# Where the sample blocks of a feed-forward layer stand, and which pair's product GpSimd forms, in a decoder layer on eight cores

## The chip, the cores and the metric

The kernel runs on the 8 cores of one Trainium2 chip. Every core works on its own prompt sequence and on its own share of the sample sequences; no core waits for another. The time is the device time in microseconds (us) of the slowest core. Six units of a core matter: TensorE (PE), VectorE (DVE), ScalarE (ACT), GpSimd (POOL), SyncE (SP, which here only issues DMAs), and the 16 DMA engines. Each of the five engines has an instruction stream of its own, written out by hand in the kernel, and runs it strictly in order; semaphores tie the streams together.

## What is computed

One layer of a decoder. Phase 1 is a token mixer (two recurrences, HGRN2 and retention), phase 2 a convolutional feed-forward network (FFN), which is where most of the change lies:

```
h = rmsnorm(x);  x = x + token_mix(h)            # phase 1: w_in, two recurrences, w_out
h = rmsnorm(x)
up = h @ w_up                                    # 1024 -> 5632 (u half and g half)
ext = concat([buf, up], axis=1)
c = conv_b + sum(ext[:, j:j+nt] * conv_w[j] for j in range(3))   # over positions
u, g = split(c)
x = x + (silu(g) * u) @ w_down                   # 2816 -> 1024
y = rmsnorm(x)
```

A prompt has 2048 tokens and starts from zero state; the 128 sample sequences have 8 tokens each and bring their states along (two recurrent ones and two rows for the convolution).

## The kernel before

A core has 17 tiles of 128 tokens: 16 of its prompt and one of its 16 sample sequences. Phase 1 goes tile by tile: a hand-interleaved start for the first three steps, then a loop `for i in range(3, 17)`, in which the sample sequences' states are worked on one unit at a time (`so`, `su` on PE, `load_sin` on SP). What is left of the last tiles (`tail(c)`) is done within the first FFN supertile.

The FFN goes in four supertiles (`s` = 0 to 3) of four prompt tiles (512 tokens) each. A supertile first does its **up** part, 22 pairs `c` of up-projection blocks; a pair is block `f` = 44s+2c (the gate half) and block f+1 (the u half). One block passes through

1. PE: 8 matmuls into one of four PSUM banks (L1233),
2. ACT: `cc[f % 4]` = bank times the last conv weight plus the bias (L1562), and a two-column copy `carry` (L1567),
3. DVE: the two other conv terms, added into `cc` in place (L1915, L1918; the second one's end is called the conv's end below),
4. POOL, in s = 1 to 3: two columns from the supertile before are added (L804, semaphore `p_cv`).

For a pair ACT then forms `sgl` = silu of the gate block (L1532) and POOL the product `actT[:, c]` = `cc` of the u block times `sgl` (L823, semaphore `p_act`). There are four `cc` buffers, so two pairs: ACT may write block 2c+1 of pair c only when the product of pair c-2 has been formed (it waits for `p_act`), and block 2c when the silu of pair c-2 has been. PE may start a block when the conv of the fourth block before it has ended.

Then comes the **down** part: `for n in DOWN[s]`, two halves of 512 columns each, and for each half 22 matmuls with `actT[:, c]` (L1208), so 176 for four prompt tiles. The first half needs all the 22 products in order of c.

The sample tile's up blocks (44 of 128 columns: PE L1248, ACT L1581 and L1584, DVE L1927 and L1930, POOL L828, semaphore `p_cvs`) stand behind prompt pairs: `sample_ft(s, c)` says which block `q` stands behind pair c. Two sample blocks make one product on DVE (L1893, function `products`), for which DVE waits for `p_cvs`. DVE also forms one output row block `yx` (L1900) behind pair 1.

The weights: `w_in` and `w_out` come in at the start through POOL's queue; the FFN's `Wfi` overwrites the regions of `w_in` once the last tile has used them, `Wfo` follows in five loads, the last one issued by POOL in `tail(17)`, once the store of `h2s` has landed.

Of the kernel before, what the change touches and what calls it, by code (L numbers as in the profile page):

```python
# [48 lines left out]
def build_program():  # L49
# [306 lines left out]
    with contextlib.ExitStack() as stack:  # L356
# [49 lines left out]
        def sync(e):  # L406
# [48 lines left out]
            e.wait_ge(l_win[GA], 16)  # L455
            load_sin(1)
            e.wait_ge(l_win[GB], 16)
# [38 lines left out]
            e.wait_ge(o_s, 16 * 8)  # L496
            e.dma_start(out=wnf[:], in_=wnf_d).then_inc(l_wnf, 16)
# [67 lines left out]
        def pool(e):  # L565
# [44 lines left out]
            e.memset(qz[1][:], 0.0).then_inc(p_init, 1)  # L610

# [76 lines left out]
            for i in range(3, 17):  # L688
# [98 lines left out]

            for s in range(4):
# [5 lines left out]
                for c in range(22):  # L794
# [53 lines left out]
        def tensor(e):  # L848
# [282 lines left out]
            Pgb(1)  # L1131
            so(0)
# [3 lines left out]
            su(1, 2)  # L1136
            Pqk(2)
            T1(3)
            PkT(2)
            for i in range(3, 17):  # L1140
# [20 lines left out]
                Pgb(i)  # L1161
# [888 lines left out]
```

## Time and profile before

| | us |
|---|---|
| median of 3 runs | 948.85 (948.46 to 950.84) |
| the profiled execution, its own time | 952.32 |
| its span on the slowest core (core 6) | 950.6 |
| spans of the eight cores | 943.0 to 950.6 |
| PE busy on core 6 | 881.3 (93%) |
| DVE, ACT, POOL busy | 627.3, 505.0, 375.8 |

The stages on core 6: start until 135.5 us, loop of phase 1 until 421.1, then for s = 0 to 3 the up parts from 421.1, 561.8, 687.8 and 810.9, and the down parts from 517.7, 650.1, 773.2 and 896.3. The busy times say that PE is the engine to watch nearly everywhere; they don't say which chain of the other engines PE would wait for if that chain grew. For that the spacing of the single instructions within a stage has to be read. The profiled execution took 1.7 us more than its slowest span and 3.5 us more than the median.

### The profile page before, as it was taken

Reading aid. Unit: us, or ns where it says so; the run is one execution under the profiler, and the core shown is the slowest. Engines: PE = TensorE matmul, PEld = TensorE weight load, DVE = VectorE, ACT = ScalarE, POOL = GpSimd, SP = SyncE. Lnnn points to the kernel's source line nnn. Section 1 sums busy time; section 2 is a strip of 40 time slices with the busy share of each in tenths; the row PEclk is TensorE's granted clock in tenths of the full one; section 3 lists DMA queues with packets and bytes.
Section 4 is the critical chain, followed back from the end, with each engine's and each line's share of the span. In section 5 each row is a group of like instructions: output and inputs, shape, how many; then the busy total and the mean of one; then the engine's idle time right before and its main releaser. Section 6 shows DMA issues by size and latency. Waiting matters only on the chain.

```text
span 950.6 us, 20209 instructions; the slowest of 8 cores (943.0 to 950.6 us)
## 1 busy us (share of the span) xinstructions
PE 881.3 (93%) x5939; PEld 476.1 (50%) x5992; DVE 627.3 (66%) x1089; ACT 505.0 (53%) x1139; POOL 375.8 (40%) x728
## 2 busy tenths in 40 slices
PE   3987899999999999998999899999999999999997
PEld 2654566556656555554444344444444444444443
DVE  1856566767676767677777248885288872788822
ACT  3335666666676766657665125664166641566511
POOL 5015455555444444464543124443044430344401
PEclk9998999999999999999999899999999999999999
DMA  8998343222332233279999431001220011300012
GB/s 178 166 179 161 109 121 112 94 105 106 105 105 105 105 105 105 92 154 163 189 198 191 121 119 51 7 7 46 88 95 7 7 51 68 113 10 4 6 45 110
DMA packets 33208, 92.83 MB, mean 98 GB/s; under 512 B 3536, under 2 KB 9936, under 8 KB 33104
## 3 DMA queue, kind: packets, MB, share of 16 engines
q1 hardware_dynamic: 25776, 63.77, 19.5%
q0 software_dynamic: 7328, 27.79, 18.5%
q8 instruction: 52, 0.85, 0.4%
q14 instruction: 52, 0.43, 0.2%
HBM read 88.68 MB, written 30.65 MB: 126 GB/s over the span
## 4 chain that ended last, share of the span: by engine, by line
PE 41%; DVE 17%; issue 12%; ACT 12%; DMA 10%; POOL 5%; ACTq 1%; DVEq 1%; POOLq 0%; SPq 0%
PE ps L1208 16%; PE ps L888 10%; PE ps L1233 8%; DMA RA_win<-w_in 5%; DVE cc L1915 5%; DVE cc L1918 4%; ACT cc L1562 3%; ACT og L1384 2%; DVE Pc L1654 2%; DVE G L1644 2%; DVE S L1736 2%; PE ps L1066 1%; DMA Wfo<-w_fo 1%; ACT og L1382 1%; ACT ccS L1581 1%
## 5 line engine op out<-in xcount | busy, mean ns | idle before, releaser
L1233 PE MATMUL ps<-h2T,RA_wfi 128*128 128x512 bf16 x1280 | 287.3, 379 | 7.1 <-DVE cc L1918 7.1
L1233 PEld LDWEIGHTS ps<-h2T,RA_wfi 128*128 128x128 bf16 x1280 | 121.7, 98 | 152.1 <-issue 14.9
L888 PE MATMUL ps<-RA_win,hT 128*128 128x512 bf16 x783 | 182.5, 383 | 5.6 <-DMA RA_win<-w_in 3.7
L1208 PE MATMUL ps<-Wfo,actT 128*128 128x512 bf16 x688 | 154.0, 384 | 4.3 <-DMA Wfo<-w_fo 3.3
L1915 DVE SCALAR_TENSOR_TENSOR cc<-ps,convw,cc 128x511 f32<-128x511 f32 x176 | 131.2, 745 | 32.3 <-ACT carry L1567 30.4
L1918 DVE SCALAR_TENSOR_TENSOR cc<-ps,convw,cc 128x510 f32<-128x510 f32 x176 | 131.8, 749 | 19.0 <-DVE cc L1915 0.9
L1562 ACT ACTIVATE cc<-ps,convw 128x512 f32<-128x512 f32 x176 | 132.9, 778 | 20.2 <-PE ps L1233 14.7
L823 POOL TENSOR_TENSOR actT<-cc,sgl 128x512 bf16<-128x512 f32 x88 | 103.0, 1172 | 57.2 <-DVE cc L1918 46.8
L888 PEld LDWEIGHTS ps<-RA_win,hT 128*128 128x128 bf16 x816 | 77.8, 99 | 87.6 <-issue 8.0
L1532 ACT ACTIVATE sgl<-cc 128x512 bf16<-128x512 f32 x88 | 55.4, 630 | 120.8 <-POOL cc L804 101.3
L1208 PEld LDWEIGHTS ps<-Wfo,actT 128*128 128x128 bf16 x704 | 69.5, 99 | 88.1 <-issue 7.3
L1946 DVE TENSOR_TENSOR X<-ps,X 128x512 f32<-128x512 f32 x34 | 23.2, 691 | 111.5 <-PE ps L1208 111.5
L1601 ACT ACTIVATE xj<-X 128x1024 bf16<-128x1024 f32 x16 | 16.9, 1057 | 125.8 <-DVE X L1946 125.8
L804 POOL TENSOR_TENSOR cc<-cc,hl 128x2 f32<-128x2 f32 x132 | 25.7, 195 | 131.3 <-DVE cc L1918 131.3
L1066 PE MATMUL ps<-RA_wout,ogT 128*128 128x512 bf16 x269 | 62.7, 386 | 2.6 <-DMA RA_wout<-w_out 2.4
L1729 DVE TENSOR_TENSOR scm<-ps,cbf 128x1024 bf16<-128x1024 f32 x16 | 19.6, 1224 | 62.5 <-PE ps L1003 62.5
L751 POOL TENSOR_SCALAR st<-st 128x1 f32<-128x1 f32 x16 | 3.0, 190 | 126.1 <-ACT xj L1601 126.1
L1066 PEld LDWEIGHTS ps<-RA_wout,ogT 128*128 128x128 bf16 x272 | 26.7, 99 | 36.5 <-issue 7.6
L869 PE MATMUL ps<-hT,RA_win 128*128 128x128 bf16 x544 | 35.1, 227 | 2.4 <-DVE hT L1615 1.5
L614 POOL TENSOR_SCALAR st<-st 128x1 f32<-128x1 f32 x14 | 2.8, 197 | 84.6 <-ACT xn L1294 84.6
L869 PEld LDWEIGHTS ps<-hT,RA_win 128*128 128x128 bf16 x544 | 33.2, 102 | 2.8 <-issue 2.8
L621 POOL TENSOR_SCALAR st<-st 128x1 f32<-128x1 f32 x17 | 4.8, 282 | 72.3 <-ACT xn L1401 72.1
(186 smaller groups left out, 1359.9 us busy)
## 6 DMA issues: line engine op xcount, KB each, us to landing
RA_wfi<-w_fi POOLq DMA_DIRECT2D x10, 1024.0 KB, 19.8
X<-x SPq DMA_DIRECT2D x18, 512.0 KB, 3.9
x1s<-X SPq DMA_DIRECT2D x17, 512.0 KB, 3.1
X<-x1s SPq DMA_DIRECT2D x17, 512.0 KB, 3.2
RA_win<-w_in POOLq DMA_DIRECT2D x8, 1024.0 KB, 26.3
Sin<-ss SPq DMA_DIRECT2D x16, 512.0 KB, 5.1
nss<-Sin SPq DMA_DIRECT2D x16, 512.0 KB, 3.5
y<-X SPq DMA_DIRECT2D x16, 512.0 KB, 2.6
```

The lines of the kernel that those rows point to most:

```text
L804: e.tensor_tensor(out=cv[:, 0:2], in0=cv[:, 0:2], in1=hl[:, gft, :], op=ALU.add).then_inc(p_cv, 1)
L823: e.tensor_tensor(out=actT[:, c, :], in0=cc[f % 4][:], in1=sgl[j % 2][:], op=ALU.mult).then_inc(p_act, 1)
L869: ins = e.matmul(quarter(fbank(i), h), lhsT=Win[:, FA, k, h * 128:(h + 1) * 128], rhs=hT[i % 3][:, k, :], start=k == 0, stop=k == 7)
L888: ins = e.matmul(bank(bk), lhsT=hT[i % 3][:, k, :], rhs=Win[:, m, k, :], start=k == 0, stop=k == 7)
L1066: ins = e.matmul(bank(ybank(k) + hf), lhsT=ogT[:, j, :], rhs=Wout[:, hf, j, :], start=j == 0, stop=j == 7)
L1208: return e.matmul(bank(dbank(nd)), lhsT=lhs, rhs=Wfo[:, c, hf * 512:(hf + 1) * 512], start=c == 0, stop=c == 21)
L1233: ins = e.matmul(bank(f % 4), lhsT=w, rhs=h2T[:, :, k, :], start=k == 0, stop=k == 7)
L1532: e.activation(out=sgl[j % 2][:], in_=cc[f % 4][:], func=AF.Silu).then_inc(a_sgl, 1)
L1562: e.activation(out=cv[:], in_=up, func=AF.Identity, scale=convw[:, 88 + gft:89 + gft], bias=convw[:, 132 + gft:133 + gft]).then_inc(a_cv, 1)
L1915: k = own.mark(e.scalar_tensor_tensor(out=cv[:, 1:512], in0=up[:, 0:511], scalar=w1, in1=cv[:, 1:512], op0=ALU.mult, op1=ALU.add))
L1918: e.scalar_tensor_tensor(out=cv[:, 2:512], in0=up[:, 0:510], scalar=w0, in1=cv[:, 2:512], op0=ALU.mult, op1=ALU.add).then_inc(d_cv, 1)
L1946: e.tensor_tensor(out=Xh, in0=bank(dbank(nd)), in1=Xh, op=ALU.add).then_inc(d_dn, 1)
```

## The change

Seven edits, of which the first three lie in the FFN:

- **The sample blocks.** `sample_ft` puts one behind each of the 44 pairs of s = 1 and s = 2 and none in s = 3; before, two of every three pairs of s = 1, 2, 3 had one (15, 15 and 14 blocks). The sample product follows in each odd pair, right behind that pair's own sample block; before, in the pair without a sample block.
- **The silu one block later.** ACT forms the silu of pair c-1 behind the first block of pair c, and the last one behind the loop.
- **The product one pair later.** POOL forms the product of pair c-1 in pair c, behind the two-column adds of both blocks of pair c and ahead of the sample block's add; the last product comes behind the loop. In s = 0, where there are no such adds, it comes behind `tail(c-1)`.
- **Wout.** Its DMAs are issued at the front of POOL's work, behind those of `w_in`; before, POOL waited there until the last piece of `w_in` had landed. `rsx(3)` goes ahead of `rp(2)`.
- **SP.** The second sample state `load_sin(1)` is issued after the last piece of `w_in` (GB) instead of after the one before it; the three residual loads at the end of s = 0 wait for the last `Wfo` piece, and the load of `wnf` goes behind them.
- **Regions of Wfi.** The pieces go to the regions of `w_in` in another order (`wreg`), with the matching waits; the loads stand at the same places.
- **Small moves in phase 1** on PE, ACT and DVE: `T1(3)`, `hTx(3)`, `sqx(3)`, `xnx(3)` earlier in the start, `Po` ahead of `su`, `PkT` ahead of `Pga`, `ktx` ahead of `gax` in the loop.

```diff
     def sample_ft(st_, c):
         n = 22 * (st_ - 1) + c
-        return 2 * (n // 3) + n % 3 if n >= 0 and n % 3 < 2 else -1
+        return n if 0 <= n < 44 else -1
     def sample_pair(st_, c):
         n = 22 * (st_ - 1) + c
-        return n // 3 if n >= 0 and n % 3 == 2 else -1
+        return n // 2 if 0 <= n < 44 and n % 2 else -1
...
-            e.wait_ge(l_win[GA], 16)
+            e.wait_ge(l_win[GB], 16)
             load_sin(1)
-            e.wait_ge(l_win[GB], 16)
             load_sin(2)
...
+            e.wait_ge(l_wfo[4], 16)
             for r in range(3):
                 load_r(r)
...
             rp(0)
-            e.wait_ge(l_win[GB], 16)
-            for hf in range(2):
-                e.dma_start(out=Wout[:, hf].rearrange("p k n -> p (k n)"), in_=w_out_d[:, hf * 4096:(hf + 1) * 4096],
-                            max_dma_last_dim=8192).then_inc(l_wout[hf], 16)
+            rsx(3)
             rp(2)
-            rsx(3)
             mvp(0)
...
-                    e.tensor_tensor(out=actT[:, c, :], in0=cc[f % 4][:], in1=sgl[j % 2][:], op=ALU.mult).then_inc(p_act, 1)
+                    if c > 0:
+                        product(s, c - 1)
                     if q >= 0:
                         cv3 = ccS[q % 4][:].rearrange("p (j t) -> p j t", t=8)
...
                     if s == 0:
                         tail(c)
+                product(s, 21)
...
-                        if f % 2 == 1:
-                            silu(f - 1)
+                        if part == 1 and c > 0:
+                            silu(f - 2)
```

**In the FFN on POOL.** `cc_45` to `cc_48` are the four conv buffers in the order of the blocks: 45 and 46 are a pair's gate and u block, 47 and 48 the next pair's; `ccS` are sample blocks. Before, in the second supertile, two pairs and the sample blocks behind them:

```order
L804 TENSOR_TENSOR cc_45_92<-cc_45_92,hl_51_98 128x2 [waits d_cv]
L804 TENSOR_TENSOR cc_46_93<-cc_46_93,hl_51_98 128x2 [waits d_cv]
L823 TENSOR_TENSOR actT_43_90<-cc_46_93,sgl_49_96 128x512 [waits a_sgl,p_cv]
L828 TENSOR_TENSOR ccS_74_123<-ccS_74_123,HS_81_130 128x16x2 [waits p_hs,d_cvs]
L804 TENSOR_TENSOR cc_47_94<-cc_47_94,hl_51_98 128x2 [waits d_cv]
L804 TENSOR_TENSOR cc_48_95<-cc_48_95,hl_51_98 128x2 [waits d_cv]
L823 TENSOR_TENSOR actT_43_90<-cc_48_95,sgl_50_97 128x512 [waits a_sgl,p_cv]
L828 TENSOR_TENSOR ccS_75_124<-ccS_75_124,HS_81_130 128x16x2 [waits p_hs,d_cvs]
```

After, POOL in the same supertile:

```order
L832 TENSOR_TENSOR cc_45_92<-cc_45_92,hl_51_98 128x2 [waits d_cv]
L832 TENSOR_TENSOR cc_46_93<-cc_46_93,hl_51_98 128x2 [waits d_cv]
L814 TENSOR_TENSOR actT_43_90<-cc_48_95,sgl_50_97 128x512 [waits a_sgl,p_cv]
L840 TENSOR_TENSOR ccS_74_123<-ccS_74_123,HS_81_130 128x16x2 [waits p_hs,d_cvs]
L832 TENSOR_TENSOR cc_47_94<-cc_47_94,hl_51_98 128x2 [waits d_cv]
L832 TENSOR_TENSOR cc_48_95<-cc_48_95,hl_51_98 128x2 [waits d_cv]
L814 TENSOR_TENSOR actT_43_90<-cc_46_93,sgl_49_96 128x512 [waits a_sgl,p_cv]
L840 TENSOR_TENSOR ccS_75_124<-ccS_75_124,HS_81_130 128x16x2 [waits p_hs,d_cvs]
```

The product behind the adds of blocks 45 and 46 now reads block 48, that of the pair before, so block 48 stays occupied until the conv of block 46 has ended.

**In the FFN on DVE.** The same supertile; L1915 and L1918 are a prompt block's conv, L1927 and L1930 a sample block's, L1893 is the sample product. Before:

```order
L1927 SCALAR_TENSOR_TENSOR ccS_75_124<-ps,convw_7_49,ccS_75_124 128x16x7 [waits a_cvs,a_ncs]
L1930 SCALAR_TENSOR_TENSOR ccS_75_124<-ps,convw_7_49,ccS_75_124 128x16x6 [waits own_d]
L1915 SCALAR_TENSOR_TENSOR cc_45_92<-ps,convw_7_49,cc_45_92 128x511 [waits a_cv,a_cy]
L1918 SCALAR_TENSOR_TENSOR cc_45_92<-ps,convw_7_49,cc_45_92 128x510 [waits own_d]
L1915 SCALAR_TENSOR_TENSOR cc_46_93<-ps,convw_7_49,cc_46_93 128x511 [waits a_cv,a_cy]
L1918 SCALAR_TENSOR_TENSOR cc_46_93<-ps,convw_7_49,cc_46_93 128x510 [waits own_d]
L1893 TENSOR_TENSOR actS_44_91<-ccS_75_124,sglS_78_127 128x128 [waits a_sgs,p_cvs]
```

After, DVE (the lines moved by 14):

```order
L1929 SCALAR_TENSOR_TENSOR cc_47_94<-ps,convw_7_49,cc_47_94 128x511 [waits a_cv,a_cy]
L1932 SCALAR_TENSOR_TENSOR cc_47_94<-ps,convw_7_49,cc_47_94 128x510 [waits own_d]
L1929 SCALAR_TENSOR_TENSOR cc_48_95<-ps,convw_7_49,cc_48_95 128x511 [waits a_cv,a_cy]
L1932 SCALAR_TENSOR_TENSOR cc_48_95<-ps,convw_7_49,cc_48_95 128x510 [waits own_d]
L1941 SCALAR_TENSOR_TENSOR ccS_75_124<-ps,convw_7_49,ccS_75_124 128x16x7 [waits a_cvs,a_ncs]
L1944 SCALAR_TENSOR_TENSOR ccS_75_124<-ps,convw_7_49,ccS_75_124 128x16x6 [waits own_d]
L1907 TENSOR_TENSOR actS_44_91<-ccS_75_124,sglS_78_127 128x128 [waits a_sgs,p_cvs]
```

The sample product came a whole pair behind the second sample block's conv; now it is the very next instruction, and the next prompt conv stands behind it.

**At the start on POOL.** `rt` is the rotary intermediate, `st` the norm's statistics, `pw` those of the gates. Before:

```order
L681 DMA RA_wout_69<-w_out 128x2x2048 [waits l_win7]
L681 DMA RA_wout_69<-w_out 128x2x2048
L632 TENSOR_TENSOR qtok_33_80<-rt_31_78,rt_32_79 128x512 [waits d_rope,t_qk,t_u]
L633 TENSOR_TENSOR ktok_54_101<-rt_31_78,rt_32_79 128x512
L614 TENSOR_SCALAR st_10_52<-st_10_52 128x1 [waits a_sq]
L617 TENSOR_TENSOR st_10_52<-st_10_52,cst_9_51 128x1 [waits own_p]
```

After, POOL from `ktok` of the step before on:

```order
L642 TENSOR_TENSOR ktok_55_102<-rt_31_78,rt_32_79 128x512
L623 TENSOR_SCALAR st_10_52<-st_10_52 128x1 [waits a_sq]
L626 TENSOR_TENSOR st_10_52<-st_10_52,cst_9_51 128x1 [waits own_p]
L641 TENSOR_TENSOR qtok_33_80<-rt_31_78,rt_32_79 128x512 [waits d_rope,t_qk,t_u]
L642 TENSOR_TENSOR ktok_54_101<-rt_31_78,rt_32_79 128x512
L653 TENSOR_TENSOR pw_19_61<-mv_16_58 128x8 [waits d_mv]
```

The wait for the last piece of `w_in` is gone from POOL's stream.

## Rows read from the trace of the kernel before

**Rows 1.** Windows, core 6: stretch, length, busy of five engines, granted clock, DMA share, GB/s.
```profile
517.70:561.75 44.05, 40.38 (x172) 17.86 (x175) 11.54 (x15) 6.90 (x14) 6.95 (x11) 0.92 0.46 138
561.75:650.05 88.30, 84.42 (x473) 40.90 (x473) 74.40 (x120) 51.80 (x140) 40.21 (x92) 1.00 0.08 30
650.05:687.82 37.77, 37.61 (x172) 17.11 (x175) 12.10 (x18) 6.80 (x15) 5.40 (x13) 1.00 0.23 84
687.82:773.17 85.35, 83.85 (x473) 41.01 (x473) 73.20 (x119) 51.76 (x139) 39.66 (x91) 1.00 0.10 32
810.94:896.34 85.40, 83.66 (x466) 40.45 (x465) 73.34 (x119) 51.76 (x139) 38.93 (x87) 1.00 0.09 30
```
**Rows 2.** The page's costliest groups: line, tiles, form, count | busy, mean ns | idle before, releaser.
```profile
L1233 PE MATMUL ps<-h2T,RA_wfi 128*128 128x512 bf16 x1280 | 287.3, 379 | 7.1 <-DVE cc L1918 7.1
...
L1532 ACT ACTIVATE sgl<-cc 128x512 bf16<-128x512 f32 x88 | 55.4, 630 | 120.8 <-POOL cc L804 101.3
```
**Rows 3.** Timeline of POOL, third supertile: start, length, engine, line, tiles, [idle before].
```profile
731.41 1.16 POOL L823 TENSOR_TENSOR actT<-cc,sgl 128x512 bf16<-128x512 f32 x1
732.52 0.25 POOL L828 TENSOR_TENSOR ccS<-ccS,HS 128x32 f32<-128x32 f32 x1
...
735.06 0.20 POOL L804 TENSOR_TENSOR cc<-cc,hl 128x2 f32<-128x2 f32 x1 [1.32 <-DVE cc L1918]
```
**Rows 4.** Timeline of DVE, the same stretch.
```profile
732.66 0.75 DVE L1918 SCALAR_TENSOR_TENSOR cc<-ps,convw,cc 128x510 f32<-128x510 f32 x1
733.32 0.74 DVE L1915 SCALAR_TENSOR_TENSOR cc<-ps,convw,cc 128x511 f32<-128x511 f32 x1
734.17 0.75 DVE L1918 SCALAR_TENSOR_TENSOR cc<-ps,convw,cc 128x510 f32<-128x510 f32 x1
734.89 0.29 DVE L1893 TENSOR_TENSOR actS<-ccS,sglS 128x128 bf16<-128x128 f32 x1
735.56 0.75 DVE L1915 SCALAR_TENSOR_TENSOR cc<-ps,convw,cc 128x511 f32<-128x511 f32 x1 [0.37 <-ACT carry L1567]
```
**Rows 5.** Timeline of ACT, the same stretch.
```profile
734.63 0.76 ACT L1562 ACTIVATE cc<-ps,convw 128x512 f32<-128x512 f32 x1
735.29 0.16 ACT L1567 ACTIVATE carry<-ps 128x2 f32<-128x2 f32 x1
```
**Rows 6.** Timeline of POOL, end of the first supertile.
```profile
517.04 0.81 POOL L578 DMA_DIRECT2D Wfo<-w_fo  x1 [7.21 <-DMA h2s<-h2st]
517.87 2.28 POOL L823 TENSOR_TENSOR actT<-cc,sgl 128x512 bf16<-128x512 f32 x2
```
**Rows 7.** Timeline of ACT, end of the first supertile.
```profile
519.14 0.78 ACT L1562 ACTIVATE cc<-ps,convw 128x512 f32<-128x512 f32 x1 [4.18 <-POOL actT L823]
```
**Rows 8.** Waits of PE, 420 to 620: what for, us in total, times, longest.
```profile
PE ps L1208 <- DMA Wfo<-w_fo: 3.3, 1, 3.3
```
**Rows 9.** Timeline of PE, start of the second supertile.
```profile
565.21 0.61 PE L1248 MATMUL ps<-h2S,W 128*128 128x128 bf16 x8
565.65 3.62 PE L1233 MATMUL ps<-h2T,W 128*128 128x512 bf16 x16
```
**Rows 10.** Timeline of DVE, start of the second supertile: its second conv.
```profile
567.33 0.75 DVE L1918 SCALAR_TENSOR_TENSOR cc<-ps,convw,cc 128x510 f32<-128x510 f32 x1
```
**Rows 11.** Timeline of all engines around one `yx`, third supertile.
```profile
698.16 1.30 DVE L1900 SCALAR_TENSOR_TENSOR X<-X,st,wnf 128x1024 f32<-128x1024 f32 x1
...
698.53 1.95 POOL L823 TENSOR_TENSOR actT<-cc,sgl 128x512 bf16<-128x512 f32 x1
```
**Rows 12.** Waits of PE, 56 to 130 (the start).
```profile
PE ps L1083 <- ACT Sinb L1418: 2.6, 2, 2.1
PE ps L1066 <- DMA RA_wout<-w_out: 2.4, 1, 2.4
PE ps L1052 <- DVE og L1755: 2.1, 1, 2.1
```
**Rows 13.** Timeline of POOL, the start.
```profile
67.87 1.46 POOL L681 DMA_DIRECT2D RA_wout<-w_out  x2 [19.13 <-DMA RA_win<-w_in]
```
**Rows 14.** Waits of PE, 135.5 to 397.8 (the loop of phase 1).
```profile
PE ps L1099 <- DVE S L1736: 6.7, 11, 0.8
```

More of the change, by code:

```diff
@@ L524, in load_r @@
                 e.dma_start(out=X[XS2[r % 3]][:], in_=x1_d[n]).then_inc(l_r[r % 3], 16)
+            e.wait_ge(l_wfo[4], 16)
             for r in range(3):
                 load_r(r)
+            e.wait_ge(o_s, 16 * 8)
+            e.dma_start(out=wnf[:], in_=wnf_d).then_inc(l_wnf, 16)
             r = 0
             for s in range(4):
-                for q in ((), range(3), range(3, 7), range(7, 11))[s]:
+                for q in ((), range(5), range(5, 11), ())[s]:
                     store_sc(q)
@@ L610, in pool @@
             e.memset(qz[1][:], 0.0).then_inc(p_init, 1)
+            for hf in range(2):
+                e.dma_start(out=Wout[:, hf].rearrange("p k n -> p (k n)"), in_=w_out_d[:, hf * 4096:(hf + 1) * 4096],
+                            max_dma_last_dim=8192).then_inc(l_wout[hf], 16)
             def rsx(i):
@@ L713, in pool @@
                 if i == 16:
-                    for m, t in ((VA, t_va), (VB, t_vb), (GA, t_ga), (GB, t_gb)):
+                    for p, t in ((4, t_va), (5, t_vb), (6, t_gb), (7, t_ga)):
                         e.wait_ge(t, 17)
-                        load_wfi(m)
+                        load_wfi(p)
             def tail(c):
@@ L786, in older, with product @@
                 e.tensor_tensor(out=h0, in0=h0, in1=HS1[:], op=ALU.add).then_inc(p_hs, 1)
+            def product(s, c):
+                f = 44 * s + 2 * c + 1
+                j = f // 2
+                e.wait_ge(a_sgl, j + 1)
+                if s > 0:
+                    e.wait_ge(p_cv, f - 43)
+                else:
+                    e.wait_ge(d_cv, f + 1)
+                if f == 1:
+                    e.wait_ge(t_ga, 17)
+                    e.wait_ge(t_qk, n_qk(16))
+                    e.wait_ge(t_us, 32)
+                    e.wait_ge(d_kT, 17)
+                if f == 39:
+                    e.wait_ge(o_sin[0], 16 * n_sin(0))
+                    e.wait_ge(o_sin[1], 16 * n_sin(1))
+                if c == 0 and s > 0:
+                    e.wait_ge(t_dn, 2 * sum(len(DOWN[x]) for x in range(s)))
+                e.tensor_tensor(out=actT[:, c, :], in0=cc[f % 4][:], in1=sgl[j % 2][:], op=ALU.mult).then_inc(p_act, 1)
             for s in range(4):
@@ L1131, in tensor @@
             Pgb(1)
+            T1(3)
             so(0)
@@ L1231, in tensor @@
                         for k in range(8):
-                            w = W01[:, c, k, part, :] if c < 2 else Wfi[:, c - 2, k, part, :]
+                            w = W01[:, c, k, part, :] if c < 2 else Wfi[:, 2 * wreg(c // 2 - 1) + c % 2, k, part, :]
                             ins = e.matmul(bank(f % 4), lhsT=w, rhs=h2T[:, :, k, :], start=k == 0, stop=k == 7)
@@ L1246, in tensor @@
                         for k in range(8):
-                            w = W01[:, cS, k, pS, :] if cS < 2 else Wfi[:, cS - 2, k, pS, :]
+                            w = W01[:, cS, k, pS, :] if cS < 2 else Wfi[:, 2 * wreg(cS // 2 - 1) + cS % 2, k, pS, :]
                             ins = e.matmul(quarter(bk, 0), lhsT=w, rhs=h2S[:, k, :], start=k == 0, stop=k == 7)
@@ L1589, in scalar @@
                         tail(c)
+                silu(44 * s + 42)
                 for n in DOWN[s]:
```

51 lines of the change are left out of this document (18 added, 33 removed).

## The prediction

> **What bounds the kernel now.** I read the windows by stage first. In the FFN's up parts PE is busy 84.42 of 88.30 us, 83.85 of 85.35 and 83.66 of 85.40, at clock 1.00 [rows 1]. All of PE's waits ahead of up blocks come to 7.1 us, all for a conv on DVE [rows 2]. So at most 7 us are to be had there, and the question turns round: does the new order give PE more to wait for? The busy shares don't tell that, because the engines behind PE form a ring through the four conv buffers. It is to be read in the timelines, from one instruction's start to the next one's. The page's longest wait of a FFN group, 101.3 us of ACT's silu for POOL's two-column add [rows 2], is idle time of an engine that is not the bound; filling it is worth nothing by itself.
>
> PE's own cost: 176 down matmuls take 37.77 us [rows 1], so 0.2146 each. A pair of up blocks, 16 of the same shape, takes 3.43, a sample block 0.44 (565.21 to 565.65) [rows 9]. A pair with its sample block takes 3.87.
>
> **The product one pair later: a ring through all four engines.** ACT may write the u block of pair c only when the product of pair c-2 has been formed. Before, POOL formed that behind the adds of pair c-2, two pairs ahead. Now it does so behind the adds of pair c-1. From the conv's end of one u block to the next one's:
> - conv's end (734.92) to the add's start 735.06: 0.14; the add 0.20; the product 1.16 [rows 3, 4];
> - product's end to ACT's `cc`: 519.14 against 517.87 + 1.16, 0.11 [rows 6, 7];
> - `cc` and `carry`, 734.63 to 735.45: 0.82, and 0.11 until DVE starts [rows 4, 5];
> - the conv, 733.32 to 734.92: 1.60 [rows 4].
>
> The sum is 4.14 us a pair. PE needs 3.87 with a sample block, 3.43 without: the ring sets the pace. The silu one block later costs nothing beside it, since ACT forms it while the ring waits for POOL.
>
> **The sample product behind its own block.** In every odd pair of s = 1, 2 DVE now waits for the sample block's add, which on POOL stands behind the product; DVE's next prompt conv is queued behind that wait, and PE waits for the conv. From the odd pair's last conv: 0.14 + 0.20 to the product, 1.11 to the sample add's start and 0.25 for it [rows 3], a handover of 0.11, 0.30 for the sample product until the next conv may start (735.19, from 734.89), 1.51 from one conv's start to the next one's (0.85 + 0.66), 1.60 for the second [rows 4]: 5.22 us. Before, this wait had a whole pair of cover. Two pairs take 4.14 + 5.22 = 9.36, PE needs 7.74.
>
> **The two FFN edits, stage by stage.** Times from a supertile's start. In s = 1 the first pair's last conv ends at 6.3 (568.08 against 561.75) [rows 1, 10], the second's at PE's pace at 10.2. The third comes 5.22 + 1.30 later, since `yx` (1.30 [rows 11]) stands between: 16.7. Then 10 steps of 4.14 and 9 of 5.22 follow: 105.1 for the last. The product of pair 20 is formed only behind that: 0.14 + 0.20 + 1.16 + 0.11 make 106.7. By then PE has done the first 20 down matmuls, 4.3 us, and waits: its last up block started behind the conv of pair 19, 9.36 before, so it sits idle for 9.36 + 1.61 - 1.7 (that block) - 0.44 - 4.3 = 4.5 us. The 156 matmuls left take 33.5, and the 22nd waits once more for the sample add and the last product, 0.25 + 1.16 - 0.21 = 1.2. The end is at 141.4. Before, up and down took 88.30 + 37.77 = 126.1 in s = 1 and, with the same down part, 123.1 in s = 2 [rows 1]: **+15.3 and +18.3**. In s = 3 no sample block is left, so all steps are 4.14: 9.8 for the second pair, 4.14 + 0.3 for the one with `yx`, 19 more, 92.9; pair 20's product at 94.5, where PE reached it at 85.40 + 4.3 = 89.7; with 0.95 for the last product **+5.7**. The 14 sample blocks that leave s = 3 (6.2 us of PE) are in this: PE has become the waiting engine there, so their going gains nothing. Together +39.3. The steps are sums of handovers, each good to about 0.1 us a pair: 63 steps make this 33 to 45.
>
> **The clock behind these waits.** After the wait of 3.3 us for `Wfo` [rows 8] the down part of s = 0 ran at clock 0.92 and PE was busy for 40.38 us instead of 37.61 [rows 1]: 2.8 us. The three new waits ahead of down parts are 3.9 to 4.5 us long. I put 2 us to each, **+6**, bounds 0 and 8.4.
>
> **The end of s = 0.** PE's 3.3 us for the last `Wfo` piece should go: the residual loads no longer run beside it. But that piece's issue on POOL waits 7.21 us for the store of `h2s`, and now the product of pair 17 stands behind that wait instead of ahead of it. ACT's `cc` of pair 19 waits for it (ACT already sat 4.18 us idle there for a product [rows 6, 7]), and PE's last blocks wait for that conv. From 517.04: 0.83 for the issue, 1.16, 0.11 + 0.82 + 0.11 + 1.60 to that conv's end, 0.1, the last up block of 1.7, then the down part of 37.8: 561.3, where down ended at 561.75 [rows 1]. So nearly all of the gain is eaten by the new wait; with some earlier arrivals in the tail I take **-1.5**, from -4 (the store lands earlier) to +2 (a wait for the clock as well).
>
> **The start.** POOL's wait of 19.1 us for the last `w_in` piece goes [rows 13], with what is queued behind it. Gone should be PE's 2.4 for `Wout` and 2.1 for `og` [rows 12]; their clock dips add up to 3. Against it, the second sample state now lands at least one piece of `w_in` later, and `so(1)` on PE, which stood for the first such state and later ones 2.6 us in all [rows 12], may wait 4 instead. **-3.5**, from -5.5 to -1.
>
> **The loop of phase 1.** PE waits 6.7 us in 11 iterations for DVE's state [rows 14]; `Po` ahead of `su` can fill that. The chain from one iteration's readout to the next one's leaves little slack, so I take **-1.9**, from -3.5 to -1. The regions of `Wfi` in another order cost nothing: the same loads stand at the same places of POOL's queue, behind matmuls of the same last step.
>
> **Sum.** -3.5 - 1.9 - 1.5 + 39.3 + 6 = +38.4. On the profiled execution, 952.3, that is 990.7. It lay 3.5 above the median, so I forecast 987 as the time.
>
> **Rivals.** (1) *Neither ring binds*, for instance because ACT gets its buffer in another way than I read. PE then sets the up parts: 22 x 3.87 = 85.1 in s = 1, 2 and 75.5 in s = 3, so -3.2, -0.2 and -9.9 and, with the other terms, -20.2: **929**, faster. The place is ACT's `cc` of the u block in s = 3: from the point where add and product together took under 0.65 us instead of 1.36, the ring would be shorter than 3.43. The rows show no such product: 5%. (2) *Only the sample wait binds*, the ring through the buffers does not: 3.87 instead of 4.14 in 11 steps of s = 1 and 2 each, PE's pace in s = 3. +12.3 + 15.3 - 9.9, two dips of 2, the rest -6.9: **964**, 6%. (3) *The clock falls within the up parts too.* PE would be idle 0.3 to 1.4 us in every pair. Three dips per part, 2.8 each less the 1 us that PE would have waited anyway, are +16: **1003**. Against it: seven waits in s = 1 of before left the clock at 1.00 [rows 1]; 6%. The Trainium skill, in "TensorE: Matmul & The Clock Gate", section "A second HAM failure mode: psum-queue depth-cycling", tells of this: frequent short idle times between groups of matmuls can swing the clock between its two levels. The trace of before, with fewer and shorter idle times, doesn't show it. (4) *The product is stretched.* It took 1.95 us once, beside `yx` on DVE [rows 11], instead of 1.16. If it did so beside every conv, 63 steps would take 0.79 more: **1037**. But the product at 731.41 ran beside convs and took 1.16 [rows 3]; 2%. The Trainium skill's "GPSIMD Engine Reference", section "1. Specifications", says the same: POOL shares its SBUF interfaces with DVE and conflicts with DVE instructions that have two SBUF inputs. `yx` has two, a conv one and a PSUM bank; by that rule 4.14 stands.
>
> **How the numbers follow.** Forecast 81%, rivals 5, 6, 6 and 2%. The forecast's own bounds: the FFN ±6, the clock -6 to +2.4, the start ±2.5, the rest -4 to +4.5; not all at one end, 968 to 1002. To leave out no more than 2 in 10 I take 965 to 1003. A measurement of this kernel can tell about 0.3%, 3 us, from no change. Slower 93%; faster 5% (rival 1); same 2%, if gains elsewhere are much larger and the rings looser at once.
>
> **What would show it.** In the changed profile: two pairs of s = 1 take 9.4 us on PE, in s = 3 each 4.1; ACT's `cc` (L1575) waits for POOL's `actT`, DVE's sample product (L1907) for POOL's `ccS`; PE's wait at L1233's counterpart is some 16 us in s = 1 and 13 in s = 3; each down part of s = 1 to 3 begins with a wait of about 4 us for POOL's product. Wrong, if the up parts of s = 1, 2 stay near 86 us; mis-sized, if the steps are there but of other lengths.

## The result, and the profile after

The changed kernel takes 985.29 us (median of 4 runs, 984.53 to 986.24) against 949.65 of the kernel before beside it (4 runs): a ratio of 1.0376, 95% interval 1.0357 to 1.0394. The profiled execution took 984.91 us, its slowest span is 983.4 (core 3). Forecast were 987 and a range of 965 to 1003. Some executions take 1 to 13% longer, with one die's cores at a lower granted clock (0.85 to 0.88 in one of e1_ring); they are left out of every median and ratio here.

The page of the changed kernel, the groups that answer to [rows 2] and two more that were not among the costly waits before (line, tiles, count | busy, mean ns | idle before, releaser):

```profile
L1246 PE MATMUL ps<-h2T,RA_wfi 128*128 128x512 bf16 x1280 | 289.7, 380 | 33.8 <-DVE cc L1932 33.4
L1575 ACT ACTIVATE cc<-ps,convw 128x512 f32<-128x512 f32 x176 | 136.6, 782 | 148.4 <-POOL actT L814 115.4
...
L1221 PE MATMUL ps<-Wfo,actT 128*128 128x512 bf16 x704 | 159.9, 390 | 11.1 <-POOL actT L814 10.9
...
L1545 ACT ACTIVATE sgl<-cc 128x512 bf16<-128x512 f32 x88 | 56.6, 643 | 9.0 <-POOL cc L832 6.0
```

ACT's silu indeed no longer waits for POOL's add (101.3 us before, 6.0 now). But ACT's `cc` now waits 115.4 us for POOL's product, and unlike the old wait this one is passed on: PE's waits ahead of up blocks grow from 7.1 to 33.4 us (27.4 of them in s = 1 to 3), and a new one of 10.9 us for the product stands ahead of the down parts.

The windows by stage, core 3, up and down part in turn from s = 0 on (columns as in [rows 1]):

```profile
413.78:516.25 102.47, 93.55 (x483) 43.49 (x481) 73.78 (x107) 65.36 (x149) 44.93 (x73) 0.98 1.02 178
516.25:554.31 38.06, 38.06 (x178) 17.26 (x177) 9.66 (x13) 4.91 (x9) 4.20 (x8) 1.00 0.41 139
554.31:651.30 96.99, 87.36 (x529) 43.84 (x528) 74.70 (x134) 56.98 (x157) 40.68 (x101) 1.00 0.09 29
651.30:695.09 43.79, 39.97 (x180) 17.56 (x177) 14.86 (x22) 7.42 (x19) 7.30 (x17) 0.96 0.21 73
695.09:792.08 96.99, 87.09 (x530) 43.95 (x528) 75.05 (x134) 56.94 (x157) 41.30 (x99) 1.00 0.09 29
792.08:837.14 45.06, 41.24 (x179) 17.86 (x177) 14.85 (x22) 7.29 (x18) 6.74 (x15) 0.92 0.21 72
837.14:923.59 86.45, 78.56 (x353) 33.23 (x352) 62.73 (x85) 44.15 (x105) 31.77 (x65) 1.00 0.07 25
923.59:983.36 59.77, 49.49 (x221) 21.78 (x219) 17.40 (x22) 9.18 (x20) 7.91 (x17) 0.95 0.17 62
```

Up and down together take 140.8 us in s = 1 and 142.1 in s = 2, 126.1 and 123.1 before [rows 1], and 146.2 in s = 3, 139.7 before: +14.7, +18.9 and +6.6. Core 3 here is set against core 6 there; in the mean of the eight cores the three are +14.7, +18.4 and +6.6. Everything ahead of s = 1 ends earlier: at 554.31 against 561.75, of which 5.7 us are common to the cores (their mean falls from 557.7 to 552.0); the rest is how far each of the two lies behind the mean of its cores.

Now the ring itself, in the third supertile, engine by engine. First PE (start, length, [idle before <- releaser]):

```profile
719.64 3.61 PE L1246 MATMUL ps<-h2T,RA_wfi 128*128 128x512 bf16 x16 [0.98 <-DVE cc L1932]
...
728.82 3.61 PE L1246 MATMUL ps<-h2T,RA_wfi 128*128 128x512 bf16 x16 [1.23 <-DVE cc L1932]
```

POOL in between:

```profile
725.25 0.20 POOL L832 TENSOR_TENSOR cc<-cc,hl 128x2 f32<-128x2 f32 x1 [1.73 <-DVE cc L1932]
725.40 1.16 POOL L814 TENSOR_TENSOR actT<-cc,sgl 128x512 bf16<-128x512 f32 x1
726.52 0.25 POOL L840 TENSOR_TENSOR ccS<-ccS,HS 128x32 f32<-128x32 f32 x1
```

ACT and DVE, which both wait for that:

```profile
722.55 0.78 ACT L1575 ACTIVATE cc<-ps,convw 128x512 f32<-128x512 f32 x1 [1.95 <-POOL actT L814]
...
726.65 0.78 ACT L1575 ACTIVATE cc<-ps,convw 128x512 f32<-128x512 f32 x1 [1.38 <-POOL actT L814]
```
```profile
720.25 0.75 DVE L1932 SCALAR_TENSOR_TENSOR cc<-ps,convw,cc 128x510 f32<-128x510 f32 x1
...
724.36 0.75 DVE L1932 SCALAR_TENSOR_TENSOR cc<-ps,convw,cc 128x510 f32<-128x510 f32 x1
...
726.87 0.29 DVE L1907 TENSOR_TENSOR actS<-ccS,sglS 128x128 bf16<-128x128 f32 x1 [1.11 <-POOL ccS L840]
...
729.44 0.75 DVE L1932 SCALAR_TENSOR_TENSOR cc<-ps,convw,cc 128x510 f32<-128x510 f32 x1
```

The u blocks' convs end 4.11 (720.25 to 724.36) and 5.08 us (724.36 to 729.44) apart: the two steps of the prediction, 4.14 and 5.22. PE's two pairs take 9.18 us. In the step of 5.08 DVE stands 1.11 us idle for `ccS`, which POOL adds behind the product. The same two lengths, 4.10 or 4.11 and 5.08 or 5.09, come back all through s = 1 and 2, apart from the first step and two longer ones in each part; in s = 3 all but the first two are 4.10 or 4.11.

The head of the down part of s = 2, PE and then POOL:

```profile
792.08 4.74 PE L1221 MATMUL ps<-Wfo,actT 128*128 128x512 bf16 x20
800.54 5.70 PE L1221 MATMUL ps<-Wfo,actT 128*128 128x512 bf16 x13 [3.72 <-POOL actT L814]
```
```profile
799.24 1.15 POOL L814 TENSOR_TENSOR actT<-cc,sgl 128x512 bf16<-128x512 f32 x1
```

PE does exactly 20 matmuls and waits 3.72 us for the product of pair 20; behind the wait 13 matmuls take 5.70 us, twice their usual time, and the granted clock of the stage is 0.92.

### The profile page after: what moved, and what is told of

Same layout as the page of the kernel before. It is cut to its first block, busy times and chain, and to the rows that moved or that the text cites. A ratio compares the mean times of both kernels' runs of the same rounds, so it can differ in the third digit from the quotient of the medians.

```text
span 983.4 us, 20262 instructions; the slowest of 8 cores (978.3 to 983.4 us)
## 1 busy us (share of the span) xinstructions
PE 889.6 (90%) x5992; PEld 475.0 (48%) x5992; DVE 619.4 (63%) x1089; ACT 509.3 (52%) x1139; POOL 374.0 (38%) x728
## 4 chain that ended last, share of the span: by engine, by line
PE 30%; DVE 18%; POOL 16%; issue 14%; DMA 10%; ACT 9%; POOLq 1%; DVEq 1%; ACTq 1%; SPq 0%
PE ps L1221 16%; PE ps L1246 9%; DVE cc L1929 6%; DMA RA_win<-w_in 5%; DVE cc L1932 5%; POOL actT L814 4%; DMA h2s<-h2st 4%; POOL S L675 2%; ACT og L1397 2%; POOL mv L667 2%; PE ps L901 2%; DVE Pc L1668 2%; DVE G L1658 2%; ACT og L1395 1%; POOL qtok L641 1%
## 5 line engine op out<-in xcount | busy, mean ns | idle before, releaser
L1246 PE MATMUL ps<-h2T,RA_wfi 128*128 128x512 bf16 x1280 | 289.7, 380 | 33.8 <-DVE cc L1932 33.4
L1575 ACT ACTIVATE cc<-ps,convw 128x512 f32<-128x512 f32 x176 | 136.6, 782 | 148.4 <-POOL actT L814 115.4
L901 PE MATMUL ps<-RA_win,hT 128*128 128x512 bf16 x816 | 189.2, 379 | 2.1 <-DMA RA_win<-w_in 2.1
L1221 PE MATMUL ps<-Wfo,actT 128*128 128x512 bf16 x704 | 159.9, 390 | 11.1 <-POOL actT L814 10.9
L814 POOL TENSOR_TENSOR actT<-cc,sgl 128x512 bf16<-128x512 f32 x88 | 101.7, 1157 | 39.8 <-ACT sgl L1545 29.0
L757 POOL TENSOR_SCALAR st<-st 128x1 f32<-128x1 f32 x16 | 3.0, 190 | 136.1 <-ACT xj L1615 136.1
L623 POOL TENSOR_SCALAR st<-st 128x1 f32<-128x1 f32 x14 | 2.8, 197 | 100.5 <-ACT xn L1307 100.5
L1629 DVE TENSOR_TENSOR hT<-ps,small 128x1024 bf16<-128x1024 bf16 x17 | 20.8, 1225 | 21.0 <-PE ps L872 20.9
```

Of the source, the lines that this page charges most:

```text
L901: ins = e.matmul(bank(bk), lhsT=hT[i % 3][:, k, :], rhs=Win[:, m, k, :], start=k == 0, stop=k == 7)
L1221: return e.matmul(bank(dbank(nd)), lhsT=lhs, rhs=Wfo[:, c, hf * 512:(hf + 1) * 512], start=c == 0, stop=c == 21)
L1246: ins = e.matmul(bank(f % 4), lhsT=w, rhs=h2T[:, :, k, :], start=k == 0, stop=k == 7)
L1575: e.activation(out=cv[:], in_=up, func=AF.Identity, scale=convw[:, 88 + gft:89 + gft], bias=convw[:, 132 + gft:133 + gft]).then_inc(a_cv, 1)
```

## The experiments

All times are medians, with the ratio to the kernel before run on the same chip beside it. A step, below, is the time from the conv's end of one u block to that of the next.

**The parts of the change, each alone.** Silu and product one pair later, on the kernel before:

```diff
+                    if c > 0:
+                        product(s, c - 1)
...
-                        if f % 2 == 1:
-                            silu(f - 1)
+                        if part == 1 and c > 0:
+                            silu(f - 2)
```

> The kernel before with one part of the change: silu one block later and the product one pair later (behind both two-column adds); sample blocks, start, loop and SP as before. Theory (ring through the conv buffers): every pair of s = 1 to 3 takes 4.14 us, also those without a sample block, so the up parts become about 95 us until the product of pair 20 and each down part begins with a wait; s = 1 +3.5, s = 2 +6.5, s = 3 +5.7, and 0 to 2.8 per down part for the clock: 949 + 16 + about 4 = 969 (965 to 974). ACT's cc waits for POOL's actT in nearly every pair. Rival (only the sample product's wait binds, the ring does not): pairs stay at 3.9 us and less, 949 within 3.

Measured: 972.11 us, 1.0229 (1.0206 to 1.0251). The theory's sizes hold: all steps of s = 1 to 3 but the first two of each part and two more are 4.10 or 4.11 us, with a sample block in them or without. The second of the two below has none:

```profile
849.57 0.75 DVE L1926 SCALAR_TENSOR_TENSOR cc<-ps,convw,cc 128x510 f32<-128x510 f32 x1
...
853.68 0.75 DVE L1926 SCALAR_TENSOR_TENSOR cc<-ps,convw,cc 128x510 f32<-128x510 f32 x1
...
857.79 0.75 DVE L1926 SCALAR_TENSOR_TENSOR cc<-ps,convw,cc 128x510 f32<-128x510 f32 x1
```

The stages s = 1 to 3 lose 4.7, 6.3 and 7.8 us by it in the mean of the cores. The first supertile's up part takes 98 to 103 us on the eight cores instead of 96.5. Later, core 4's windows of the down part of s = 1 and of both parts of s = 3:

```profile
649.79:692.33 42.54, 39.45 (x172) 17.46 (x175) 12.18 (x18) 6.46 (x14) 6.37 (x13) 0.96 0.21 75
...
822.60:910.21 87.61, 85.43 (x465) 39.40 (x465) 71.90 (x118) 51.83 (x138) 37.23 (x86) 1.00 0.09 29
910.21:970.84 60.63, 50.12 (x215) 21.89 (x218) 18.25 (x26) 9.71 (x23) 8.39 (x19) 0.92 0.17 63
```

The up part hardly grows (87.6 against 85.3 on this core before), since PE may run ahead of the convs by its four banks; the ring is paid where the down part begins, 60.6 against 54.5. Whoever looks at the up part alone sees 2.3 of the 8.5 us that s = 3 loses on this core.

The sample blocks alone, on the kernel before:

```diff
-        return 2 * (n // 3) + n % 3 if n >= 0 and n % 3 < 2 else -1
+        return n if 0 <= n < 44 else -1
...
-        return n // 3 if n >= 0 and n % 3 == 2 else -1
+        return n // 2 if 0 <= n < 44 and n % 2 else -1
```

> The kernel before with one part of the change: a sample block behind each of the 44 pairs of s = 1 and 2, its product right behind every second one; silu, product, start, loop and SP as before. Theory (DVE's wait for the sample add behind POOL's product): the step from an odd to an even pair takes about 5.3 us, the other about 4.0, so two pairs 9.3 against 7.74 of PE; s = 1 +8.8, s = 2 +11.8, s = 3 without sample blocks -2: 949 + 18 = 967 (963 to 971). Rival (this wait costs something only where POOL's product comes a pair late): two pairs stay near 8, s = 1 and 2 +1 to +2 each, s = 3 -6 or so: 946.

Measured: 965.49 us, 1.0160 (1.0136 to 1.0185). The wait for the sample add costs by itself, with POOL's product at its old place: most steps of s = 1 and 2 are 5.27 and 4.00 us in turn, DVE waits 23.5 us for POOL's `ccS` ahead of the 22 sample products, and each of these takes 0.29 us as before. Up parts of s = 1 and s = 3, core 4:

```profile
559.02:658.06 99.04, 88.32 (x530) 44.47 (x530) 76.54 (x134) 55.27 (x156) 42.91 (x102) 1.00 0.08 29
...
832.26:909.40 77.14, 76.93 (x353) 34.04 (x353) 62.95 (x86) 44.75 (x106) 33.65 (x66) 1.00 0.08 28
```

s = 1 loses 10.7, s = 3 gains 8.3, since PE has nothing else to wait for there (76.93 of 77.14 us busy). I had given s = 3 only 2.

The rest, without the three FFN edits (the sample blocks and the silu go back in the same way):

```diff
-                    if c > 0:
-                        product(s, c - 1)
+                    product(s, c)
```

> The changed kernel with the three FFN edits taken back (sample blocks, silu and product as in the kernel before): what is left is Wout early, SP's order, the regions of Wfi, and the small moves in the start and the loop. Theory: start -2 to -6, loop of phase 1 -1.9, and the end of s = 0 gains up to 4, since the product of pair 17 is back ahead of the wait for the store: 949 - 8 = 941 (939 to 944). Rival (the gains of the start and at the end of s = 0 go into other waits): 946 to 949.

Measured: 941.17 us, 0.9907 (0.9889 to 0.9926), as expected. The three parts alone give +22.0, +15.4 and -9.0 us, +28.4 in sum; the whole change gives +35.6. Two places make up the 7 us between, with small differences of the other sign elsewhere. In s = 3 the going of the sample blocks gains 8.2 alone and hardly anything beside the ring (+6.6 with both, +7.8 with the ring alone, in the mean of the cores). And s = 0, where the rest alone gains 5.0 us, gains 1.4 together with the late product.

**The ring opened.** One move on POOL in the changed kernel:

```diff
                     if q >= 0 and q % 4 == 0:
                         older(q // 4)
+                    if c > 0:
+                        product(s, c - 1)
                     for part in (1, 0):
...
-                    if c > 0:
-                        product(s, c - 1)
```

> The changed kernel with one move: POOL forms the product of pair c-1 ahead of the two-column adds of pair c instead of behind them; silu, sample blocks and all else as in the changed kernel. Theory: the ring is open (PE's 3.43 a pair in s = 3, about 76 us for its up part), and the sample add comes 0.7 us sooner in odd pairs, so two pairs of s = 1, 2 take about 8.4 instead of 9.2; no wait ahead of the down parts. s = 1 -14, s = 2 -15, s = 3 -16: 985 - 45 = 940 (936 to 946). Rival (the pace comes from the sample product's wait alone): s = 3 stays at 86, two pairs near 9: 975 or more.

Measured: 950.03 us, 0.9997 (0.9985 to 1.0008): 35 us back by moving one instruction, but 10 short of the expectation. s = 3's up part is 76.0 as expected; those of s = 1 and 2 are 92.7 and 91.2. Part of the 10 lies in the expectation itself: its 8.4 us for two pairs make 92.4 for eleven, while its gains of 14 and 15 us need some 89. The trace names what else holds these parts up. DVE's sample product, one odd pair and the next:

```profile
724.52 1.15 DVE L1907 TENSOR_TENSOR actS<-ccS,sglS 128x128 bf16<-128x128 f32 x1 [0.50 <-POOL ccS L840]
...
733.54 0.29 DVE L1907 TENSOR_TENSOR actS<-ccS,sglS 128x128 bf16<-128x128 f32 x1 [0.50 <-POOL ccS L840]
```

And what POOL does beside them:

```profile
724.37 1.16 POOL L814 TENSOR_TENSOR actT<-cc,sgl 128x512 bf16<-128x512 f32 x1
...
733.58 0.51 POOL L786 TENSOR_TENSOR HS<-scR,convw 128x128 f32<-128x128 f32 x1
```

An instruction of 0.29 us [rows 4] takes 1.15 in the first case: it begins 0.15 us behind POOL's product and ends 0.14 behind its end. That is so in 12 of the 22 sample products. In the other 10 it begins 0.04 us ahead of another product of POOL (`HS`, of the sample blocks), and takes 0.29, while `HS` takes 0.51 instead of the 0.40 of the kernel before. Most steps with the long one are 5.34 or 5.35 us, most with the short one 4.48. The median is 1.152 us here, 0.293 in the kernel before and in the changed one.

Two more kernels tell that from other reasons. With one of its inputs in PSUM:

```diff
-                e.activation(out=sglS[:], in_=ccS[q % 4][:], func=AF.Silu).then_inc(a_sgs, 1)
+                e.activation(out=quarter(O1, 2), in_=ccS[q % 4][:], func=AF.Silu).then_inc(a_sgs, 1)
...
-                e.tensor_tensor(out=actS[:, q // 2, :], in0=ccS[q % 4][:], in1=sglS[:], op=ALU.mult)
+                e.tensor_tensor(out=actS[:, q // 2, :], in0=ccS[q % 4][:], in1=quarter(O1, 2), op=ALU.mult)
```

> The kernel of e4_prodfront with sglS, one of the two inputs of the sample product, in PSUM instead of SBUF (the sample blocks move to two other banks for it). In e4 the sample product took a median of 1.15 us instead of 0.29, each time beside POOL's product (724.52 to 725.67 beside 724.37 to 725.53). Theory (the two share a way into SBUF as long as DVE reads two SBUF inputs): with one input in PSUM it takes 0.3 to 0.4 us although it still meets POOL's product; the odd step shrinks by 0.8 us, the up parts of s = 1, 2 from 92.7 and 91.2 to about 88, the time from 950 to 943 (940 to 946). Rival (it is long because its input or its semaphore comes late, whatever memory it lies in): 950.

```profile
724.69 0.29 DVE L1908 TENSOR_TENSOR actS<-ccS,ps 128x128 bf16<-128x128 f32 x1 [0.50 <-POOL ccS L840]
```
```profile
724.54 1.16 POOL L814 TENSOR_TENSOR actT<-cc,sgl 128x512 bf16<-128x512 f32 x1
```

Still behind the same wait of 0.50, still beside POOL's product in 12 of 22 cases, and all 22 are 0.29 us long (0.286 to 0.290); `HS` is back at 0.40, and most steps are 4.48 in either case. The up parts fall to 89.0 and 87.9. The time is 947.22, 0.9945 (0.9926 to 0.9965), a gain of some 4 us instead of 7: the down parts of s = 1 and 2 take 39.7 instead of 38, since this kernel needs a wait for the last sample block there (PE waits 3.0 us for DVE's `ccS` in all).

And with the sample product one pair later instead, away from POOL's:

```diff
-        return n // 2 if 0 <= n < 44 and n % 2 else -1
+        return n // 2 - 1 if 2 <= n <= 44 and n % 2 == 0 else -1
```

> The kernel of e4_prodfront with one more move: the sample product of two blocks comes one pair later, in the even pair, behind that pair's sample block. Theory: the wait for the sample add has a whole pair of cover again, so DVE's work sets the pace of two pairs: 4 convs of 1.51, 2 sample blocks of 0.74 and 0.25 for the product, 7.8 us, PE 7.74; s = 1 about 87, s = 2 about 86, s = 3 stays at 76: 950 - 11 = 939 (936 to 942). Rival (what is left in s = 1, 2 is not that wait, but the rest of the ring through ACT): 92 and 91 us as in e4_prodfront, 950.

Measured: 937.77 us, 0.9861 (0.9845 to 0.9878), as expected: the up parts of s = 1 and 2 are 85.8 us both, with the sample product at 0.28 us.

**The end of s = 0.** In the changed kernel POOL's wait for the store of `h2s` and the product behind it, then ACT, then PE (core 3):

```profile
508.12 0.81 POOL L583 DMA_DIRECT2D Wfo<-w_fo  x1 [12.84 <-DMA h2s<-h2st]
508.95 2.28 POOL L814 TENSOR_TENSOR actT<-cc,sgl 128x512 bf16<-128x512 f32 x2
```
```profile
510.22 0.78 ACT L1575 ACTIVATE cc<-ps,convw 128x512 f32<-128x512 f32 x1 [7.08 <-POOL actT L814]
```
```profile
512.91 3.55 PE L1246 MATMUL ps<-h2T,RA_wfi 128*128 128x512 bf16 x8 [4.63 <-DVE cc L1932]
```

The wait passes through three engines in 4.8 us and costs PE 4.63, and the 8 matmuls behind it take 3.55 us, nearly as long as 16 of them do elsewhere (3.61). One number moved on POOL:

```diff
-                elif c == 17:
+                elif c == 18:
```

> The changed kernel with one move at the end of s = 0: POOL's wait for the store of h2s, with the issue of the last Wfo load behind it, comes one pair later, so that the product of pair 17 stands ahead of it again. Theory: PE's waits of 4 to 5 us there go (102 and 98 us of the up part become 97), and the load still lands in time: 985 - 4 = 981 (979 to 983). Rival (the wait returns ahead of the down part, where PE needs the last Wfo piece): 985.

Measured: 981.76 us, 1.0323 (1.0306 to 1.0340), 3.5 less than the changed kernel (5.0 by the ratios); its up part of s = 0 falls to 95 to 99 us and the down part stays at 38. Both moves together, on the open ring:

> The kernel of e5_both with the move of e6_tail18 at the end of s = 0. Theory: the two gains add, since they lie in different stages: 939 - 5 = 934 (931 to 937), faster than the kernel before and than the changed one. Rival (one of them is eaten by another wait): 939.

Measured: **930.50 us, 0.9789 (0.9775 to 0.9804)**, faster than both kernels. The gains add: this move gives some 7 us here. Its up parts of s = 1, 2 and 3, core 0:

```profile
550.65:636.67 86.02, 85.97 (x529) 44.36 (x529) 77.24 (x141) 60.29 (x162) 44.39 (x107) 1.00 0.10 34
...
674.44:760.46 86.02, 85.97 (x530) 44.38 (x530) 77.35 (x142) 60.11 (x163) 43.64 (x104) 1.00 0.10 33
...
798.23:874.42 76.19, 76.14 (x354) 34.56 (x354) 66.24 (x89) 48.22 (x110) 33.53 (x68) 1.00 0.08 29
```

PE is busy for all but 0.05 us of each: no wait is left in these three up parts.

**The silu at its old place.** The same sample blocks, with the sample product one pair later, but silu and product of a pair within the pair, as in the kernel before:

> The changed kernel with silu and product of a pair as in the kernel before, all 44 sample blocks in s = 1 and 2, and the sample product one pair later, in the even pair. Theory: the ring is open and the sample wait is covered, but a pair with a sample block takes about 4.0 us, as in the kernel before, since there ACT's silu waits for POOL's add of the gate block and the next block's cc is queued behind it: s = 1 90, s = 2 88, s = 3 77: 941 + 2 + 3 - 8 = 938 (935 to 941). Rival (the early silu costs nothing): s = 1, 2 at 86, 933.

Measured: 950.57 us, 1.0009 (0.9999 to 1.0018), 12 more than expected. Its up parts take 95.6 and 95.2 us, with steps of 4.00 and 4.81 for the most part. Here too the sample product ran beside POOL's product, on DVE from 729.41 for 1.20 us. In 19 of 22 cases it began while POOL's product ran, took 0.53 to 1.20 us and ended 0.14 or 0.15 behind POOL's. I moved it ahead of the sample block's conv:

```diff
+                    j = sample_pair(s, c)
+                    if j >= 0:
+                        products(2 * j + 1)
                     q = sample_ft(s, c)
...
-                    j = sample_pair(s, c)
-                    if j >= 0:
-                        products(2 * j + 1)
```

> The kernel of e9_evenpair with one move on DVE: in even pairs the sample product stands ahead of the sample block's conv instead of behind it. In e9 it began at 729.41, while POOL's product (729.31 to 730.46) ran, and took 1.20 us; in e8_open's order it meets no product of POOL. Theory (the two disturb each other through the memory that both read): ahead of the block it starts some 0.4 us before POOL's product, takes 0.3 us again, two pairs take 8.0 us instead of 8.82 and the up parts of s = 1, 2 become 88 to 89 us instead of 95.5: 950.5 - 13 = 937 (934 to 941). Rival (it is long because it waits for its own input, ACT's silu, or the ring through ACT sets 8.8 anyway): 948 to 951.

```profile
719.71 0.93 DVE L1904 TENSOR_TENSOR actS<-ccS,sglS 128x128 bf16<-128x128 f32 x1 [0.85 <-ACT sglS L1550]
...
728.73 0.29 DVE L1904 TENSOR_TENSOR actS<-ccS,sglS 128x128 bf16<-128x128 f32 x1
```

Measured: 952.76 us, 1.0028 (1.0016 to 1.0039): the up parts did not shrink (97 and 95). But the move did not do what I made it for. In 12 of the 22 cases the product takes 0.29 us, and most of the steps with it are 4.39 instead of 4.81; in the other 10 it first waited for ACT, began while POOL's product ran (719.34 to 720.49 beside the first line above) and took 0.59 to 1.23 us, now ahead of the sample block's conv, and these steps are about 5.5. So the stretched product counts in this kernel too, and is not all: with 4.00 for the other pair the undisturbed two pairs take 8.4 us, where 8.0 were expected. ACT's silu waits for POOL's add of the gate block (1.47 and 1.66 us at two of them), and the sample block's work and the next `cc` are queued behind it; that this makes the rest is not shown. Nor does any run show what the late silu is worth by itself, since e5 and e8 have the product at another place too. The two together are worth 0.11 us a pair in s = 3, where no sample block stands (3.56 here and in e9, 3.45 in e4 and e5).

**The start.** PE's first matmuls on the second and third sample state in the changed kernel (ahead of the first one it does not wait):

```profile
79.18 0.27 PE L1096 MATMUL ps<-vv,scmS 128*128 128x128 bf16 x1 [5.93 <-ACT Sinb L1431]
...
87.20 0.22 PE L1096 MATMUL ps<-vv,scmS 128*128 128x128 bf16 x1 [2.35 <-ACT Sinb L1431]
```

```diff
-            e.wait_ge(l_win[GB], 16)
+            e.wait_ge(l_win[GA], 16)
             load_sin(1)
+            e.wait_ge(l_win[GB], 16)
             load_sin(2)
```

> The kernel of e8_open with SP's second sample state issued after the last but one piece of w_in again, as in the kernel before. Theory (the start's gain was eaten by this one load): PE's waits for the sample state ahead of so(0) and so(1), 6.5 to 9.1 us in e8_open, fall to about 3 and the start ends some 3 us sooner: 930.5 - 3 = 927.5 (925 to 930). Rival (the last piece of w_in then lands later by as much, since both share the DMA engines): 930 to 932.

Measured: 928.20 us, 0.9771 (0.9757 to 0.9785), 2.3 less than e8_open; the ratios' intervals overlap, but the cores tell it apart: the loop's third iteration starts at 125.7 to 130.0 instead of 129.5 to 130.9, and the mean of the eight spans is 922.7 to 925.1 us in the five runs, where it was 926.5 to 926.9 in four. PE's waits there:

```profile
PE ps L902 <- DMA RA_win<-w_in: 4.0, 3, 2.3
PE ps L1097 <- ACT Sinb L1432: 2.5, 1, 2.5
```

The wait for the state fell from 6.5 to 9.1 us (on the cores of e8_open) to 2.5; a part came back as a wait for `w_in`, 2.3 to 4.6 us where it was 1.7 to 3.6, in the direction of the rival.

## Why the prediction was right, and where its steps missed

- **The ring through the conv buffers**: right. 4.11 us against 4.14; ACT waits for `actT` in nearly every pair. e1_ring shows it alone, e4_prodfront shows it gone.
- **The sample product's wait**: right, 5.08 against 5.22. e2_sched shows it alone. The terms too large are the 0.30 from the sample product to the next conv (726.87 to 727.08, 0.21) and the add's 0.20 (the product starts 0.15 behind it, 725.25 to 725.40).
- **The down parts' heads**: PE waited 3.7, 3.7 and 3.5 us for the product of pair 20, forecast 4.5 and 3.9; the 20 matmuls before it are as foretold. The step that failed is the second wait, 1.2 and 0.95 us for the last product: PE does the 21 matmuls of the second half ahead of the 22nd of the first, and no such wait is in the trace. I had read the halves as one behind the other; the first half does need all 22 products in order, but its last matmul comes behind those 21.
- **The signs**: the windows' waits were to be some 16 us of PE in the up part of s = 1 and 13 in that of s = 3; they are 9.6 and 7.9. That does not speak against the ring: by the prediction's own steps the last up block of s = 1 ends at about 98 us, 13 above PE's 85.1, so 16 did not follow from them, and the measured part is 97.0 with PE busy for 87.4.
- **The clock**: forecast 2 us per down part; PE was busy 1.9, 3.2 and 2.3 us longer than where the clock was at or near 1.00 (39.97 and 41.24 against the 38.06 of s = 0, 49.49 against 47.22 in e8_open). The waits of 3.5 to 3.7 us ahead of them went with granted clocks of 0.96, 0.92 and 0.95. Right within its bounds; rival 3, a falling clock within the up parts, is out, at 1.00 in all three, with idle times of 0.96 to 1.55 us in every second pair of s = 1 and 2. By the Trainium skill's "TensorE: Matmul & The Clock Gate", section "A second HAM failure mode: psum-queue depth-cycling", short frequent idle times can swing it; these did not.
- **FFN together**: +40.2 (14.7 + 18.9 + 6.6) where 39.3 + 6 were booked. The 5 too much are in the main the second wait (3.4) and the steps, which were a little shorter than booked (2.7 in all), less 1.4 of clock.
- **s = 0**: -1.4 in the mean of the cores, forecast -1.5; the mechanism, a gain eaten by the product's new place behind the wait for the store, is shown by e6_tail18. In the mean the up part grew by 3.5 and the down part shrank by 4.9.
- **The start**: -2.6 in the mean of the cores (132.4 to 129.7 us at the loop's third iteration), forecast -3.5. The waits for `Wout` and `og` are gone as foretold. The term that missed is PE's wait for the sample states: 5.9 us for the second one and 8.3 in all, not 4; e11_open_sin shows the load's place as its cause.
- **The loop**: -1.7 (285.6 to 283.9), forecast -1.9. Here the size is no proof of the reason given: PE's wait of 6.7 us for DVE's state is gone, but one of 9.1 us for `og` (11 times) stands in its place. No run takes the small moves apart.
- **Rival 2** is excluded by e1_ring (+22 us with the old sample blocks), rival 1 by the traces. Rival 4, a stretched product on POOL, did not come: the mean of `actT` is 1157 ns, 1174 at most. The Trainium skill's "GPSIMD Engine Reference", section "1. Specifications", names contention with DVE instructions that have two SBUF inputs, and a conv has one; the trace agrees.

That the total came out 2 us off is thus a sum of misses of both signs, and in part luck: 5 us too much loss in the FFN, about 1 too much gain ahead of it, and a median of the kernel before 0.8 above the one that the forecast started from. Of the change itself, +38.4 were booked and the medians differ by 35.6.

## What to carry to other kernels

Before an instruction is moved to "one step later", list the buffers that it frees: with two pairs of buffers, a product formed one pair later, behind work of the next pair, closes a ring through every engine, whose length is the sum of all handovers and no engine's busy share. Moving the same product ahead of two small adds of that pair (e4_prodfront) took back 35 us, with all the rest left as it was. And look for the cost where the stage ends: PE can hide a slow ring behind its banks until the next stage needs the last product.

## What the runs showed of the hardware

That sharing hits DVE too was not expected. A DVE product of two SBUF tensors that begins while a POOL product of two SBUF tensors runs ends 0.14 to 0.15 us behind it, unless it began within its last 0.1 us: it takes 1.15 us in e4_prodfront and 0.53 to 1.20 in e9_evenpair instead of 0.29, while POOL's keeps its 1.16. Where DVE's began first, it kept its 0.29 and POOL's grew: `HS` from 0.40 to 0.51 in e4_prodfront. Beside `yx` (two SBUF inputs, 1.30 us long, begun 0.37 us earlier) POOL's product grew to 1.95 [rows 11]. So in these traces the one that began second paid. With one DVE input in PSUM the product takes 0.29 at the same place, and `HS` 0.40. The Trainium skill's "GPSIMD Engine Reference", section "1. Specifications", says that the two engines share their SBUF interfaces and that a DVE instruction with two SBUF inputs conflicts; these runs agree (1.15 us against 0.29).
